# Delta-rule inverse: the level masks made by VectorE instead of GpSimd

## The edit

GpSimd's `level_masks` is gone; it keeps the copying of the masks into `LEVELS` and the zeroing of the corners. A `mask(g, lv, e)` with the same operands and the same waits stands in VectorE's program. In the preparation of a group, the mask of level 0 follows each head's triangle, and the three masks of level 1 stand before the three attention products. In level `lv` (1 to 4), the three masks of level `lv + 1` stand before the first subtraction. The number of masks stays 36 of 128 x 256, 18 for each group.

```diff
--- before.py
+++ after.py
@@ -528,30 +528,14 @@
                 lv = con("level", 7 * P)[o:o + 64].rearrange("p (l n) -> p l n", l=7)
                 pool.tensor_copy(LEVELS[o:o + 64], lv[:, 0:6, o:o + 64]).then_inc(sems["eps"], 1)
                 pool.tensor_copy(IDC[o:o + 64], con("ident")[o:o + 64, o:o + 64]).then_inc(sems["eps"], 1)
-            pool.wait_ge(sems["eps"], 6)
-
-            def level_masks(g):
-                for lv in range(6):
-                    for e in range(3):
-                        if lv == 0:
-                            pool.wait_ge(sems["lt"], 3 * g + e + 1)
-                        elif lv == 2:
-                            pool.wait_ge(sems["lv_x"], 18 * g + e + 1)
-                        elif lv > 2:
-                            pool.wait_ge(sems["lv_y"], 18 * g + 3 * (lv - 3) + e + 1)
-                        pool.tensor_tensor(chunks(BT[e][lv % 2]), chunks(LTC[e]), four(LEVELS[:, lv, :]), ALU.mult)\
-                            .then_inc(sems["bt"], 1)
-
             def zero_corners(g):
                 pool.wait_ge(sems["bt"], 18 * g + 18)
                 for n in range(3 * g, 3 * g + 3):
                     pool.wait_ge(sems["kr_mm"], n + 1)
                     pool.memset(chunks(QKV[64:P, 6 + n, :])[:, :, 0:64], 0.0).then_inc(sems["zeroed"], 1)
 
-            level_masks(0)
             zero_corners(0)
             pool.wait_ge(sems["zeroed"], 3)
-            level_masks(1)
             zero_corners(1)
             pool.wait_ge(sems["zeroed"], 6)
             for n in range(3):
@@ -2542,6 +2526,15 @@
 
             def delta_net():
 
+                def mask(g, lv, e):
+                    if lv == 0:
+                        dve.wait_ge(sems["lt"], 3 * g + e + 1)
+                    elif lv == 2:
+                        dve.wait_ge(sems["lv_x"], 18 * g + e + 1)
+                    elif lv > 2:
+                        dve.wait_ge(sems["lv_y"], 18 * g + 3 * (lv - 3) + e + 1)
+                    tt(chunks(BT[e][lv % 2]), chunks(LTC[e]), four(LEVELS[:, lv, :]), ALU.mult).then_inc(sems["bt"], 1)
+
                 def prepare(g):
                     for e in range(3):
                         n = 3 * g + e
@@ -2569,15 +2562,22 @@
                         tt(chunks(LOFF[e]), chunks(PS[0:64, 3 + e, 256:512]), off_corner(DT[e]), ALU.mult)
 
                     triangle(0)
+                    if g == 0:
+                        dve.wait_ge(sems["eps"], 6)
+                    mask(g, 0, 0)
                     triangle(1)
+                    mask(g, 0, 1)
                     low_corner(0)
                     triangle(2)
+                    mask(g, 0, 2)
                     first_level(0)
                     low_corner(1)
                     first_level(1)
                     low_corner(2)
                     first_level(2)
                     for e in range(3):
+                        mask(g, 1, e)
+                    for e in range(3):
                         attention(e)
 
                 def level(g, lv):
@@ -2590,6 +2590,8 @@
                         dve.wait_ge(sems["lv_x"], 18 * g + 3 * lv + e + 1)
                         dve.transpose(XTr[e], XX[e]).then_inc(sems["lv_t"], 1)
 
+                    for e in range(3):
+                        mask(g, lv + 1, e)
                     subtracted(0)
                     subtracted(1)
                     turned(0)
```

## What the kernel has to compute

```python
kb = k * beta[..., None]
lower = jnp.where(strict, jnp.einsum('nbhcd,nbhsd->nbhcs', kb, k) * decay, 0.0)
eye = jnp.eye(C, dtype=jnp.float32)
rhs = jnp.concatenate([v * beta[..., None], kb * jnp.exp(gc)[..., None]], axis=-1)
sol = lax.linalg.triangular_solve(eye + lower, rhs, left_side=True, lower=True,
                                  unit_diagonal=True)
u, w = sol[..., :Dh], sol[..., Dh:]
...
def step(state, inp):
    u_c, w_c, q_c, k_c, a_c, d_c = inp
    v_new = u_c - jnp.einsum('bhcd,bhde->bhce', w_c, state)
    o_c = jnp.einsum('bhcd,bhde->bhce', q_c, state) + jnp.einsum('bhcs,bhse->bhce', a_c, v_new)
    state = state * d_c[..., None, None] + jnp.einsum('bhcd,bhce->bhde', k_c, v_new)
    return state, o_c
```

## Where the time went without the edit

| what | before |
|---|---|
| median of 3 runs | 2053.12 us (2053.07 to 2056.68) |
| the profiled execution: its time, its span | 2053.19 us, 2051.4 us |
| TensorE (PE) busy | 2014.2 us, 98% |
| VectorE (DVE) busy | 1111.5 us, 54% |
| ScalarE (ACT) busy | 745.7 us, 36% |
| GpSimd (POOL) busy | 228.5 us, 11% |
| chain that ended last | PE 91%, DVE 5%, ACT 2%, DMA 1% |

### Its profile

How to read it: one execution, slowest core, us unless ns; L and a number is a source line. 1 busy time by engine, 2 the same in 40 slices (tenths; PEclk the granted TensorE clock), 3 DMA queues, 4 the chain that set the end, 5 groups by cost and what they waited for, 6 DMA issues and landing times.

```text
span 2051.4 us, 27461 instructions
## 1 busy us (share of the span) xinstructions
PE 2014.2 (98%) x11061; PEld 1682.5 (82%) x11061; DVE 1111.5 (54%) x1425; ACT 745.7 (36%) x1053; POOL 228.5 (11%) x205
## 2 busy tenths in 40 slices
PE   7999999999999999999999999999999999999998
PEld 7887888888888888878888888888888888888886
DVE  5774765545354453493735445466775735444453
ACT  6434544422122242585412222332663532222221
POOL 4000222400000130002200000322202010000002
PEclk9999999999999999999999999999999999999999
DMA  6221002122222322103222222234213212222221
GB/s 256 82 104 61 23 23 83 62 103 103 102 89 95 123 83 85 59 2 123 83 103 100 85 102 102 104 123 153 81 65 110 76 62 101 85 103 102 97 87 62
DMA packets 28332, 186.91 MB, mean 91 GB/s; under 512 B 3536, under 2 KB 3664, under 8 KB 6480
## 3 DMA queue, kind: packets, MB, share of 16 engines
q1 hardware_dynamic: 25200, 173.48, 23.1%
q0 software_dynamic: 2320, 11.01, 1.6%
q10 hardware_dynamic: 720, 1.11, 0.2%
HBM read 181.39 MB, written 2.10 MB: 89 GB/s over the span
## 4 chain that ended last, share of the span: by engine, by line
PE 91%; DVE 5%; ACT 2%; DMA 1%; issue 1%; POOL 0%; ACTq 0%; DVEq 0%; SPq 0%; POOLq 0%
PE PS L609 89%; DVE Y L2325 1%; DVE Y L2322 1%; DMA MX<-mem_t 1%; DVE WL L2325 1%; ACT WH L1587 1%; DVE KEEP L2729 1%; DVE Y L2729 1%; DMA STG<-weights 0%; PE PS L836 0%; ACT SQ L1587 0%; PE PS L638 0%; POOL SQA L493 0%; DVE HL L2325 0%; DVE SQ L2325 0%
## 5 line engine op out<-in xcount | busy, mean ns | idle before, releaser
L609 PE MATMUL PS<-HH,WH 128*128 128x512 f32 x1544 | 607.2, 393 | 1.0 <-DVE HL L2325 0.8
L609 PE MATMUL PS<-HH,WL 128*128 128x512 f32 x1544 | 601.2, 389 | 0.0
L609 PE MATMUL PS<-HL,WH 128*128 128x512 f32 x1544 | 590.6, 389 | 0.0
L2325 DVE TENSOR_TENSOR WL<-STG,WH 128x2048 fp32r<-128x2048 f32 (+1 forms) x160 | 358.6, 2242 | 242.5 <-ACT WH L1587 242.4
L1587 ACT ACTIVATE WH<-STG 128x2048 fp32r<-128x2048 f32 (+2 forms) x168 | 307.2, 1829 | 494.4 <-PE PS L609 493.5
L609 PEld LDWEIGHTS PS<-HH,WH 128*128 128x128 f32 x1544 | 289.9, 188 | 65.3 <-issue 4.8
L609 PEld LDWEIGHTS PS<-HH,WL 128*128 128x128 f32 x1544 | 289.9, 188 | 60.3
L609 PEld LDWEIGHTS PS<-HL,WH 128*128 128x128 f32 x1544 | 290.0, 188 | 59.4 <-issue 0.5
L609 PE MATMUL PS<-UPH,WH 128*128 128x512 f32 x832 | 324.2, 390 | 1.4 <-DVE UPL L2322 1.4
L609 PE MATMUL PS<-UPH,WL 128*128 128x512 f32 x832 | 323.7, 389 | 0.0
L609 PE MATMUL PS<-UPL,WH 128*128 128x512 f32 x832 | 323.7, 389 | 0.0
(11 more groups left out here) (335 smaller groups left out, 2051.0 us busy)
## 6 DMA issues: line engine op xcount, KB each, us to landing
STG<-weights SPq DMA_DIRECT2D x159, 1024.0 KB, 4.8
KEY_STG<-weights POOLq DMA_DIRECT2D x4, 1024.0 KB, 6.1
XT<-x_t SPq DMA_DIRECT2D x2, 1024.0 KB, 9.9
KEY_X<-mem_t POOLq DMA_DIRECT2D x2, 1024.0 KB, 5.1
out_t<-Y SPq DMA_DIRECT2D x8, 256.0 KB, 2.0
STG<-weights SPq DMA_DIRECT2D x4, 256.0 KB, 5.6
MX<-mem_t ACTq DMA_DIRECT2D x4, 256.0 KB, 7.9
CON<-consts SPq DMA_DIRECT2D x1, 1024.0 KB, 6.9
```

Of the source, the lines that this page charges most:

```text
L609: return pe.matmul(o, l, r, start=start, stop=stop, **kw)
L2325: return dve.tensor_tensor(o, a, b, op)
```

## Forecast, written ahead of the run

TensorE was taken to bound the whole program, VectorE the changed stage. 3.15 us a group ahead of the release, plus 0.9 in the first group's later levels: 3.15 + 0.9 + 3.15 = 7.2; 2053.1 + 7.2 = 2060.3 us, range 2056.8 to 2063.5.

## Timing with the edit

The edit hardly moved the run time (+0.29%).

With the masks on VectorE the kernel takes 2059.35 us, median of 12 runs (2057.56 to 2061.09), beside 2053.05 us for the kernel before, also 12 runs. The ratio is 1.0029, 95% interval 1.0021 to 1.0037, so 4.3 to 7.6 us slower. The profiled execution took 2058.44 us, its span 2056.6 us.

What follows compares the result with a forecast made beforehand.

Steps and rivals of the forecast that it cites:

- VectorE bounds this stage: From the first triangle (225.76 us) to the scaled queries (236.07 us), the chain of waits is VectorE's own work; second group alike.
- GpSimd's slower masks were off the chain: GpSimd's masks take 788 ns each beside VectorE's chain, which doesn't wait for them.
- Nine masks at 0.405 us, 3.65 us a group: Masks of levels 0, 1 and 2, ahead of the queries that release TensorE, cost 9 x 0.405 = 3.65 us.
- Half a microsecond given back when GpSimd falls silent: One subtraction before the release took 0.95 us beside GpSimd; some 0.5 us returns, leaving 3.15 us a group.
- the strongest way to no slowdown: GpSimd's traffic slows more VectorE operations; two thirds of 3.65 us return, later levels hide the rest: about 2055.5 us.
- About 0.9 us more in the first group: After the release, lateness adds up over three levels; about 0.9 us of it reaches TensorE, by estimate.
- the prediction's price: After the release, each further level puts 1.2 us of masks on VectorE, against its idle time there.
- Nothing for the second group's later levels: VectorE idles 1.85 us before the third level's subtraction in the second group, so no cost is counted.

## Review

### Why the prediction was right

The change made the kernel slower by 4.3 to 7.6 us because it put nine of the 18 masks of each group of heads, those of levels 0 to 2, onto VectorE in a stretch where VectorE, not TensorE, was what everything waited for. From a group's first triangle to the release, where the scaled queries let TensorE go on, 11.34 us before, the chain of waits was, from the second triangle on, VectorE's own operations one after the other; after the change the same stretch took 14.29 us, in both groups, and the rest of the stage took as long as before. Twice 2.95 us is 5.9 us, and the medians differ by 6.3 (2059.35 and 2053.05 us). With VectorE making only the masks of levels 3 to 5 the kernel took 2053.93 us, the same as the kernel before beside it; with only those of levels 0 to 2 it took 2060.75.

Point by point:

- That VectorE bounds this stage, and that GpSimd's slower masks were off the chain. Right: 788 ns on GpSimd were cheaper than 415 ns on VectorE, since nothing on the chain waited for them. TensorE is 98% busy over the program, and that number says nothing of these 10 us.
- Nine masks at 0.405 us, 3.65 us a group. Right, a little high. Without any masks the stretch is 10.87 us, with nine on VectorE 14.29, so 3.42 us. With the level 1 masks spread out it is 13.98, so 3.11 us is the masks' own work, 0.35 each: operations in a row overlap a little (three masks took 1.05 to 1.09 us). The other 0.31 us (0.40 in the second group) came with the order of the masks.
- Half a microsecond given back when GpSimd falls silent. Right: without any masks the stretch is 0.47 us shorter than before (0.54 in the second group). That two thirds of the masks' price would come back, which was the strongest way to no slowdown, did not happen. The sum for the first group is 3.11 + 0.31 - 0.47 = 2.95 us, where I had 3.65 - 0.5 = 3.15.
- About 0.9 us more in the first group from lateness that adds up over the later levels. Wrong: it was nothing (18.67 us from the release to the solution's first product, before and after). The lateness was mis-sized, not the way it acts. By the prediction's price, 1.2 us of masks a level, less the idle 0.72 and 0.57 us ahead of the third and fourth level's subtractions, VectorE would be some 2.3 us late at the fourth level (the prediction gives its 0.9 us as an estimate and no figure for this); it was 0.77 (the subtraction started 9.43 us after the release, 8.66 before). Three things made it small. Three masks in a row push the subtraction back by 1.0 us and not 1.2, three times. The 128 x 24 multiply just ahead of them fell from 0.80 to 0.17 us once GpSimd was silent there. And the first two subtractions of the third level, which took 0.89 us together when VectorE had to wait for TensorE, took 0.75 us when it came late. When GpSimd was made to run beside VectorE, the fourth level's subtraction was 10.33 - 8.66 = 1.67 us late; then the next product was 0.63 us late and the rest of the stage 0.69 us longer (19.36). So there is a slack of more than 0.77 and less than 1.67 us at that level, by an estimate from these two about 1.0, and the change stayed inside it. That the total came so close in spite of this term is in part luck: without it the sum is 6.3 us, which is the difference of the medians, and with it 7.2, which the interval of 4.3 to 7.6 us does not exclude either. Only the trace shows that it was wrong.
- Nothing for the second group's later levels. Right, 27.55 and 27.53 us.
- Not in the prediction at all: the level 1 masks stand together behind three first levels, so TensorE idled 3.08 us for the first of them, and its granted clock was 0.50 for some 3.3 us after it. This looks like the cause in the chain of waits, where 3.9 us of TensorE stand in this stretch. It is not: with those masks spread out the clock stayed at 1.00 and the stretch was only 0.31 us shorter, since VectorE was busy nearly all the time meanwhile; it waited 0.19 us for TensorE. How those 0.31 us divide between the late start and the slow clock stays open.

### What to carry to other kernels

Before moving work off a slow, idle engine onto a fast one, look at which engine the chain of waits runs through in that stretch; a 788 ns operation off the chain is cheaper than a 415 ns one on it. Count only what stands ahead of the point that releases the next engine, and for the rest compare the lateness with the slack there. Here half of the masks could have gone to VectorE for nothing, and the other half cost 2.95 us a group.

### What the runs showed of the hardware

GpSimd and VectorE slow each other (a GpSimd mask took 0.97 us where it started beside a mask on VectorE, 0.73 where VectorE was reading PSUM), and which operations suffer is sharper than I had assumed. VectorE's operations with both operands in SBUF stretched beside GpSimd's masks (407 to 764 ns on average for the first level's subtraction, 415 to 524 for the masks, 0.17 to 0.28 us for one of 128 x 24, which had been 0.80 us in the kernel before), those with an operand in PSUM did not (405 and 398 ns), nor did transposes (445 and 446 ns). Not each one is hit: of three subtractions two took 0.95 us and one 0.40, and in the kernel before one of three took 0.95. The Trainium skill, "SBUF — State Buffer", section "Who interferes with whom", has the rule: a VectorE instruction with two SBUF inputs contends with a GpSimd instruction that reads SBUF, and one with at most one SBUF input, outside the 2-port performance modes, does not. These traces agree with it.

TensorE's clock fell to 0.50 after an idle time of 3.08 us (and, by its mean of 0.55 and 0.59 over two stretches of 2 us, again after 3.00 us in the second group), and did not fall where the same products were spread out with idle times of 0.71, 0.89 and 0.76 us between them.
